# Ten stages in one kernel: the overflow branch and last scatter of the experts, and the start and gate order of two second mixers

### What does the change do?

1. *End of the experts.* The register load and the branch come ahead of the last expert's scatter on TensorE and VectorE. TensorE then waits until the packed outputs are stored, and multiplies both blocks without a wait between them, into banks 3 to 6, signalling each half of 512 channels; VectorE adds by halves, and norms block 0 between. ScalarE squares each half as it is added, scales block 0 and turns its eight chunks before it squares block 1. The copy at L1731 goes. The code not taken uses another weight buffer (WO, the room of GS).
2. *Second mixers by block.* Block 0 is transposed ahead of the last two down products of the feed-forward before, and turned by ScalarE in `squares`, as for a feed-forward; the gains are computed in that stage too. The projections go in the order PROJ2 (slice, block), in banks PBANK2: slices 0 and 1 for block 0, then block 1's transposes, the gate rows (banks 6 and 7) and block 1's turning, then slices 0 and 1 for block 1, then slice by slice.
3. *Gates.* Five instead of four gates stand ahead of the transposes of the grouped queries, the fifth in bank 7; groups 0 to 7 have (0,2,1,2,1,1,1,1); the second one of group 1 uses bank 6. The halved gate bias is computed at the stage's start.
4. *Norm of the differential output.* VectorE's `norm_od` is cut in two: the reduction and root (`rms_od`) stand behind the loop over the groups, the two multiplications behind the scaling of group 7 and the copies of group 6. TensorE transposes the weights of group 7 and multiplies the values of group 6 before `turn_o`, not after; ScalarE copies accordingly.

```diff
+        PROJ2 = ((0, 0), (1, 0), (0, 1), (1, 1), (2, 0), (2, 1), (3, 0), (3, 1), (4, 0), (4, 1))
+        PBANK2 = (0, 3, 1, 2, 0, 3, 1, 2, 0, 3)
+        WO = GS[:, :, :].rearrange("p a n -> p (a n)")
...
-                rg.plan(("win", st, f), s_pj(st, 2 * f + 2))
+                rg.plan(("win", st, f), s_pj(st, PROJ2.index((f, 1)) + 1))
...
-                    if b == 0 and STAGES[(st + 1) % 10] in ("ffn1", "ffn2"):
+                    if b == 0 and st + 1 < len(STAGES) and STAGES[st + 1] in ("ffn1", "ffn2", "mix2"):
                         turned(st + 1, 0, range(8))
...
-                e.wait_ge(*s_xm(st, 17))
                 for b in range(2):
-                    square(b, 0)
-                    square(b, 1)
-                scale(st + 1, 0)
-                turned(st + 1, 0, range(8))
-                scale(st + 1, 1)
+                    for h in range(2):
+                        e.wait_ge(*s_xm(st, 14 + 2 * b + h + 1))
+                        square(b, h)
+                    scale(st + 1, b)
+                    if b == 0:
+                        turned(st + 1, 0, range(8))
...
+                for n, (i, b) in enumerate(PROJ2):
+                    if n == 2:
+                        turned(st, 1, (0, 1, 4, 5))
+                        gate_rows(st, 6)
...
-                for u in range(4):
-                    gate(u, u)
+                for u in range(5):
+                    gate(u, (0, 1, 2, 3, 7)[u])
...
-                    for _ in range((0, 2, 1, 2, 1, 2, 1, 1)[i]):
-                        gate(u)
+                    for k in range((0, 2, 1, 2, 1, 1, 1, 1)[i]):
+                        gate(u, 6 if (i, k) == (1, 1) else 7)
...
+                elif st + 1 < len(STAGES) and STAGES[st + 1] == "mix2":
+                    gains(st + 1, *mod_of(st + 1))
...
                 ahead(st + 1)
-                scatter(7, 0)
-                scatter(7, 1)
                 n = e.value_load(MOSTI[0:1, 0:1], min_val=0, max_val=S)
                 with e.If(n > CAP):
                     overflow(st, g3)
-                e.tensor_copy(SM[:, 121:122], SM[:, 120:121]).then_inc(s_xm.sem, 1)
                 for b in range(2):
+                    for h in range(2):
+                        xh = X[:, b, h * 512:h * 512 + 512]
+                        e.wait_ge(*s_sct(st, 14 + 2 * b + h + 1))
+                        e.wait_ge(*s_xm(st, 13 + b))
+                        e.tensor_tensor(xh, xh, PS[:, 3 + 2 * b + h, :], ADD).then_inc(s_xm.sem, 1)
                     norm(st + 1, b)
...
-                    if i == 6:
-                        norm_od()
+                rms_od()
                 post(7)
                 copies(6)
+                norm_od()
                 copies(7)
...
-                        if h == 1 and f == last - 1 and STAGES[(st + 1) % 10] == "ffn2":
+                        if h == 1 and f == last - 1 and st + 1 < len(STAGES) and STAGES[st + 1] in ("ffn2", "mix2"):
                             turn_block(st + 1, 0)
...
-                scatter(7, 0)
-                scatter(7, 1)
                 e.wait_ge(*s_most(st, 1))
                 n = e.value_load(MOSTI[0:1, 0:1], min_val=0, max_val=S)
                 with e.If(n > CAP):
                     overflow(st)
+                e.wait_ge(*s_yc(st, 8))
+                scatter(7, 0)
+                scatter(7, 1)
...
+                    elif n == 2:
+                        turn_block(st, 1)
+                        gate_rows(st, l, 5, 6)()
+                        e.wait_ge(*s_xta(st, 12))
+                        e.wait_ge(*s_xtv(st, 4))
+                    elif n >= 4:
+
+                        i0, b0 = PROJ2[n - 4]
+                        e.wait_ge(*(s_pjv if b0 else s_pja)(st, i0 + 1))
...
                 gate(14)
+                turn_p(7)
+                values(6)
                 e.wait_ge(*s_od(st, 1))
                 e.wait_ge(*s_ex(st, 7))
                 for b in range(2):
                     turn_o(b)
-                turn_p(7)
-                values(6)
                 gate(15)
                 values(7)
```

More of the change, by code:

```diff
@@ L1045, in overflow @@
                         e.activation(EH[:, 0, 0, :], PS[:, 3, :], ACT.Sigmoid).then_inc(s_osig, 1)
-                e.wait_ge(s_oadd, 32)
             def mix2(st, l):
[L1049 to L1054, removed]
+                for n, (i, b) in enumerate(PROJ2):
+                    if n == 2:
+                        turned(st, 1, (0, 1, 4, 5))
+                        gate_rows(st, 6)
+                    if b == 0:
+                        c1 = min(512, 2304 - 512 * i)
+                        e.wait_ge(*s_pj(st, n + 1))
+                        e.activation(PR[:, 512 * i:512 * i + c1], PS[:, PBANK2[n], 0:c1], ACT.Copy).then_inc(s_pja.sem, 1)
                 e.wait_ge(*s_lamr(st, 1))
@@ L1137, in mix2 @@
                 by_channels(0)
+                copies(7)
                 for b in range(2):
                     turned_o(b)
-                copies(7)
                 gate(u + 1)
@@ L1214, in gains, with turned @@
                                        in1=VC[:, 0, row:row + 8], op0=ADD, op1=MUL).then_inc(s_scale.sem, 1)
[L1216 to L1219, removed]
+            def turned(st):
+                for c in (2, 3, 6, 7):
+                    if c == 2:
+                        e.wait_ge(*s_xtp(st, 4))
+                    dst = XT[:, c, P:2 * P]
+                    if st == 1:
+                        e.tensor_scalar(dst, turn_bank(st, 1, c), gain_of(st, c), None, MUL).then_inc(s_xtv.sem, 1)
+                    else:
+                        e.tensor_scalar(dst, turn_bank(st, 1, c), gain_of(st, c), shift_of(st, c), MUL,
+                                        ADD).then_inc(s_xtv.sem, 1)
             def t_sum(st, j, n):
@@ L1282, in ffn @@
             def ffn(st, F, finish):
[L1283 to L1291, removed]
+                turned(st)
                 a11, a21, a12, a22 = (XT[:, 4 * k:4 * k + 4, b * P:b * P + P] for k in range(2) for b in range(2))
@@ L1773, in mix2 @@
                 lam_init = 0.8 - 0.6 * float(np.exp(-0.3 * l))
[L1774 to L1778, removed]
+                turned(st)
+                bg = ROWS["b_gate_2"][1] + 16 * l
+                e.tensor_scalar(HBIAS, VC[:, 0, bg:bg + 16], 0.5, None, MUL).then_inc(s_hb.sem, 1)
+                for n, (i, b) in enumerate(PROJ2):
+                    if b == 1:
+                        c1 = min(512, 2304 - 512 * i)
+                        e.wait_ge(*s_pj(st, n + 1))
+                        e.tensor_copy(PR[:, 2304 + 512 * i:2304 + 512 * i + c1], PS[:, PBANK2[n], 0:c1]).then_inc(s_pjv.sem, 1)
                 lp = LP[:, l, :].rearrange("p (a d) -> p a d", d=64)
@@ L2494, in mix2 @@
             def mix2(st, l):
-                turn(st, gate_rows(st, l, 5))
-                for i in range(5):
+                for n, (i, b) in enumerate(PROJ2):
                     c1 = min(512, 2304 - 512 * i)
@@ L2499, in mix2 @@
                     wt = rg.view(key, 8, c1)
-                    e.wait_ge(*rg.landed[key])
-                    for b in range(2):
-                        if i >= 2:
-                            e.wait_ge(*(s_pjv if b else s_pja)(st, i - 1))
-                        elif i == 0 and b == 1:
-                            e.wait_ge(*s_xtv(st, 4))
-                            e.wait_ge(*s_xta(st, 4))
-                        for c in range(8):
-                            if i == 0 and b == 0:
-                                xt_ready(st, c)
-                            w = mm(PS[:, (2 * i + b) % 4, 0:c1], XT[:, c, b * P:b * P + P], wt[:, c, :], c == 0, c == 7)
-                        w.then_inc(s_pj.sem, 1)
+                    if b == 0:
+                        e.wait_ge(*rg.landed[key])
+                    if n == 1:
+                        e.wait_ge(*s_xta(st, 8))
+                    elif n == 2:
[6 more added lines that the diff above has]
+                        e.wait_ge(*(s_pjv if b0 else s_pja)(st, i0 + 1))
+                    for c in range(8):
+                        if n == 0:
+                            e.wait_ge(*s_xta(st, c + 1))
+                        w = mm(PS[:, PBANK2[n], 0:c1], XT[:, c, b * P:b * P + P], wt[:, c, :], c == 0, c == 7)
+                    w.then_inc(s_pj.sem, 1)
                 def turn_q(k, lo):
@@ L2537, in gate @@
                         e.wait_ge(*s_k(st, 2))
+                    elif B == 6:
+                        e.wait_ge(*s_k(st, 8))
                     elif u > 4:
```

52 lines of the change are left out of this document (24 added, 28 removed).

### What does the profiler show before the change?

How to read it: one execution, slowest core, us unless ns; L and a number is a source line. 1 busy time by engine, 2 the same in 40 slices (tenths; PEclk the granted TensorE clock), 3 DMA queues, 4 the chain that set the end, 5 groups by cost and what they waited for, 6 DMA issues and landing times.

```text
span 3004.8 us, 40650 instructions
## 1 busy us (share of the span) xinstructions
PE 2868.5 (95%) x17806; PEld 1762.1 (59%) x17806; DVE 1248.0 (42%) x2259; ACT 420.4 (14%) x1055; POOL 152.6 (5%) x221
## 2 busy tenths in 40 slices
PE   7699999789999999999998899999999999989998
PEld 5468776443333333333333777476877887566876
DVE  4847775731000000100001676153676776163544
ACT  4430003430000000000000100131100100131100
POOL 6200004200000000000000000000000000000000
PEclk9899999889999999999999899999999999999999
DMA  7237764217999999999998685423775774513542
GB/s 226 85 112 266 266 234 149 110 56 263 379 368 391 365 384 364 377 388 354 364 389 317 211 267 187 140 107 112 243 263 181 267 266 161 175 56 127 169 160 85
DMA packets 266316, 704.99 MB, mean 235 GB/s; under 512 B 9286, under 2 KB 132439, under 8 KB 241556
## 3 DMA queue, kind: packets, MB, share of 16 engines
q1 hardware_dynamic: 225072, 622.39, 56.6%
q10 hardware_dynamic: 38036, 75.61, 7.1%
q0 software_dynamic: 3024, 4.31, 0.5%
HBM read 698.07 MB, written 1.05 MB: 233 GB/s over the span
## 4 chain that ended last, share of the span: by engine, by line
PE 86%; DVE 8%; DMA 3%; ACT 1%; issue 1%; DVEq 0%; POOL 0%; SPq 0%; ACTq 0%
PE PS L1941 84%; DMA ring<-in_moe_w_up_dram 2%; DVE PS L1449 1%; DMA ring<-in_w_in_dram 1%; PE PS L2379 1%; PE PS L2209 0%; PE PS L2588 0%; PE PS L1977 0%; DVE SM L1834 0%; DVE R L1427 0%; DVE SM L1576 0%; DVE GS L1502 0%; DVE PS L1831 0%; DVE R L1424 0%; ACT R L937 0%
## 5 line engine op out<-in xcount | busy, mean ns | idle before, releaser
L1941 PE MATMUL PS<-ring,R 128*32 128x256 f32 (+2 forms) x3616 | 711.2, 489 | 0.6 <-ACT R L989 0.6
L1941 PEld LDWEIGHTS PS<-ring,R 128*32 128x32 f32 (+2 forms) x3616 | 287.1, 137 | 385.4 <-issue 354.0
L1941 PE MATMUL PS<-XT,ring 128*128 128x128 f32 (+1 forms) x2624 | 398.2, 310 | 9.8 <-ACT GS L1081 9.1
L1941 PEld LDWEIGHTS PS<-XT,ring 128*128 128x128 f32 x2624 | 365.1, 194 | 65.2 <-issue 33.8
L1941 PE MATMUL PS<-ring,GS 128*64 128x384 f32 (+4 forms) x2176 | 305.0, 527 | 0.8 <-ACT XT L1009 0.8
L1941 PE MATMUL PS<-ring,KZ 128*64 128x512 f32 (+3 forms) x2048 | 302.3, 543 | 1.8 <-DMA ring<-in_moe_w_up_dram 1.6
L1941 PEld LDWEIGHTS PS<-ring,GS 128*32 128x32 f32 (+1 forms) x2176 | 103.3, 122 | 197.1 <-issue 191.9
L1941 PE MATMUL PS<-R,ring 128*128 128x128 f32 x1856 | 216.7, 275 | 0.0
L1941 PEld LDWEIGHTS PS<-ring,KZ 128*64 128x64 f32 (+1 forms) x2048 | 99.4, 123 | 198.8 <-issue 190.4
L1941 PEld LDWEIGHTS PS<-R,ring 128*128 128x128 f32 x1856 | 211.9, 192 | 0.0
L1723 DVE TENSOR_TENSOR QT<-QT,PS 128x1536 f32<-128x1536 f32 (+1 forms) x16 | 24.9, 1554 | 440.4 <-PE PS L1941 440.4
(11 more groups left out here) (349 smaller groups left out, 2665.8 us busy)
## 6 DMA issues: line engine op xcount, KB each, us to landing
ring<-in_moe_w_gate_dram SPq DMA_DIRECT2D x32, 2048.0 KB, 11.2
ring<-in_moe_w_up_dram SPq DMA_DIRECT2D x32, 2048.0 KB, 11.3
ring<-in_moe_w_down_dram SPq DMA_DIRECT2D x32, 2048.0 KB, 10.7
ring<-in_moe_w_gate_dram SPq DMA_DIRECT2D x32, 1536.0 KB, 11.2
ring<-in_moe_w_up_dram SPq DMA_DIRECT2D x32, 1536.0 KB, 6.6
ring<-in_moe_w_down_dram SPq DMA_DIRECT2D x32, 1536.0 KB, 8.7
ring<-in_ffn_wg_dram SPq DMA_DIRECT2D x44, 1024.0 KB, 5.5
ring<-in_ffn_wu_dram SPq DMA_DIRECT2D x44, 1024.0 KB, 8.1
```

The source lines that it names most:

```text
L1941: return e.matmul(o, lhsT, rhs, start=first, stop=last)
```

### How long did it take before?

| | |
|---|---|
| median of 3 runs | 3005.47 us (3000.11 to 3005.77) |
| profiled execution, its own time | 3006.69 us |
| its span, first to last instruction | 3004.8 us |
| mean granted TensorE clock | 0.976 |
| TensorE matmul busy | 2868.5 us (95%), 17806 instructions |
| VectorE, ScalarE, GpSimd busy | 1248.0, 420.4, 152.6 us |
| stage 3, experts | about 654 to 1665 us |
| stage 5, first second mixer | about 1886 to 2119 us |
| stage 8, other second mixer | about 2551 to 2784 us |

### What was expected?

TensorE was taken as the bound, at 86% of the span. Gains of 8.4 (experts' end), 17.8 (first second mixer) and 18.2 (other) make 44.4 us, so 2962.3 for the profiled execution and a median of 2961, range 2952 to 2973.

### Did it help?

The kernel now needs 1.6% less time.

The changed kernel takes **2955.55 us** (median of 4 runs, 2951.62 to 2958.71) where the kernel before took 3005.62 beside it: ratio 0.9835, 95% interval 0.9814 to 0.9855, so 50 us faster. Forecast were 2961, with a range of 2952 to 2973. The profiled execution took 2958.14, its span 2956.3, at a mean granted clock of 0.982 (0.976 before).

A forecast was written before the change was run, and what follows sets the result against it.

The forecast's parts named there:

- End of the experts: Expert stage's end: scatter by halves and moved branches bring block 1's transposes 7.9 to 8.8 us earlier; 8.4 taken.
- cost 0: Expert stage's end: TensorE's branch, moved ahead of the scatter, ends at 1647, ahead of need, so costs 0 us.
- some 3: Expert stage's end: TensorE's branch ends some 3 us after the DMA engines come down from full load.
- It costs nothing there: Expert stage's end: VectorE has 7 us left before its first add for 2.82 of issue and about 1 of register work.
- rival 2: Expert stage's end: TensorE's moved branch is late and loses 2.3 us, giving 2963; chance 0.07.
- Start of the second mixers: Second mixers' start: beginning by block ends the first mixer's projections at 1952.16 against 1957.07, gain 4.9 us each.
- The transposes' cover: Second mixers' start: two projections of block 0, 13.7 us, cover block 1's norm.
- the lost half-clock stretch: Second mixers' start: the first projection lost 1.97 us at clock 0.50; the new projections show none at 0.50.
- rival 3: Second mixers' start: beginning by block doesn't act, projections keep the old order, 2 x 4.9 us lost, 2971; chance 0.05.
- Gates and attention: Second mixers' gates and attention: removed waits and slow products gain 12.9 us in the first; 0.4 more in the other.
- Rival 1: Attention groups: the softmax chain on VectorE and ScalarE becomes the bound, giving 2980, half-way 2970; chance 0.09.
- Rival 4: Second mixers: with gaps gone, the clock is granted less; 60 us of products at the lower level give 3021; chance 0.03.

The follow-up runs named there:

- c2_load_behind: Changed kernel with SyncE's second 2 MB load of the next gate and up weights behind its wait for the re-laid rows; 2956.42 us, ratio 0.9838.
- a1_tail: Kernel before the change with only the new end of the experts; 2994.58 us, ratio 0.9963.
- b4_bank7: Changed kernel with the second gate of group 1 in bank 7, not bank 6; 2967.27 us, ratio 0.9881.
- b1: Changed kernel without the register loads, branches and code for full experts on three engines; 2958.37 us, ratio 0.9851.
- b2_branch_behind: Changed kernel with register load and branch behind the last scatter (TensorE) and behind its four adds (VectorE); 2961.60 us, ratio 0.9858.
- a2_start: Kernel before the change with only the second mixers begun by block; 2993.77 us, ratio 0.9963.
- a3_gates: Kernel before the change with only the gate changes: five first, bank 6 in group 1, one less in group 5; 2986.48 us, ratio 0.9941.
- a4_norm: Kernel before the change with only the differential output's norm moved behind group 7's scaling; 2993.42 us, ratio 0.9961.
- b3_act_relay: Changed kernel with the last expert's six re-laying DMAs issued by ScalarE, not GpSimd; 2957.18 us, ratio 0.9847.

### Why was the prediction right?

**End of the experts, -8.4 forecast, -7.3 measured.** The halves, adds, squares and hand-over came out as summed: 7.96 for 8.2, and 8.05 for 8.01. One term was mis-sized, the "cost 0" for the branches moved under the DMA. Its reasoning on the branch's length held: the branch ended 2.6 to 2.9 us behind the weight loads' end at about 1642, for the forecast "some 3", and was not waited for; with the loads away it fell from 6.87 to 3.58 (c2_load_behind). "It costs nothing there" held for VectorE itself, which still idled 8.93 ahead of its first add. What was left out is that the branches are no idle cover for the re-laying: with them there under load the rows landed in 7.15, 7.53 and 6.01 (after, a1_tail, b4_bank7), without them in 5.51, with them behind in 5.58. So the term is 0.5 to 2.0 where I had 0 (6.01 to 7.53 less the 5.51 without the branches), and 1.7 in the trace of after (7.15 less 5.44). The other way, the time from the scatter to block 1's transposes shrank by 9.0 (25.01 to 16.01), the upper end of the sum (8.8) and not the 8.4 that I took between the ends; the two misses partly cancel. The sign that the prediction gave for rival 2, a scatter more than 5.4 behind the down products, did come up, but by another mechanism than rival 2's: the branch itself did not end late. That TensorE's and VectorE's branches, early and under load, delay the rows is shown as far as single traces can: the three that have them so and issue the rows from GpSimd are at 6.01 to 7.53, the four with the old end at 5.38 to 5.76, and b1, b2 and c2 between those (5.51, 5.58 and 5.62). Which of the two engines' branches it is was not tested apart; that it comes from packets of code among those of the rows is argued only: in the trace of after three such packets (on the two queues that the profile names instruction) lie between 1645 and 1646, among the last of the rows, but b4_bank7 has them too and lost just 0.5.

The Trainium skill's Runtime: NRT & Kernel Launch (Instruction fetch mechanics) says that a taken branch whose target is not held waits until a DMA has fetched it. This case is consistent with that: the branch's length went with the DMA load (6.87 us, 3.58 without); that the wait is a fetch, no run here shows. The 108 ns that the Trainium skill's Advanced Engine Details and Errata (Control Flow Timing) gives for a compare-and-branch were not met on TensorE even without the load, at 3.58 us.

**Start of the second mixers, -4.9 each, measured -5.2 and -4.5.** The transposes' cover, the lost half-clock stretch and the added gap-free transposes and gate rows came as summed; rival 3 is out.

**Gates and attention, -12.9 and -13.3, measured -13.7 and -14.8.** Part 3 was summed at 7.2 a mixer (2.1 added ahead and bank 6 within group 1's net 3.0) and gave 7.3 and 9.0; part 4 at 5.7 and gave 5.9 and 5.8. Bank 6 alone is worth 5.2, for 5.07 less 0.2. Of the excess of part 3 in the other mixer (9.0 for 7.3), 1.2 is a mis-sized term: its slow gate of group 1 took 6.62 there before, not 5.41 as in the first, and the sum had allowed 0.4 for all that the other mixer had more to lose.

```profile
2649.03 6.62 PE L1941 MATMUL PS<-XT,ring 128*128 128x256 f32 x16 [3.33 <-ACT GS L1081]
```

A length like that comes up in the first mixer too: a2_start had 6.69 there, and its attention took 99.27.

```profile
1978.10 6.69 PE L1944 MATMUL PS<-XT,ring 128*128 128x256 f32 x16 [3.33 <-ACT GS L1082]
```

Rival 1 is out by a3_gates. Rival 4 is out too: the mean clock rose from 0.976 to 0.982, and in stretches of one us both mixers of the kernel after were at 1.00 throughout (1870 to 2085, 2520 to 2760), where before they fell to 0.50 behind the waits (1894 to 1897, 1986 to 1989 and 2041 to 2043 in the first).

**Not in the forecast.** 2.2 of the 48.5 lie ahead of the last down products. a2_start, a3_gates and a4_norm have the code of before up to there and got there at 1640.36, 1637.50 and 1640.84: the profiled execution of before was late there. The last 0.9 also shows with part 1 or part 2 alone (283.86, 283.93) and not with the others, so it comes with the change. It lies at the very end: from the issue of the two output stores (SyncE) to the end of the span it is 5.3 in before, a3_gates and a4_norm and 4.4 in after, a1_tail and a2_start, and the stores land in 3.2 and 2.8 us (median); why, I have not found. Without these two, 45.4 stand against 44.4.

So the sum came out nearer than its terms: the end of the experts won 1.1 less than forecast, the mixers 2.2 more, and that they partly cancel is luck. The median of 2955.55 lies 5.5 under the forecast: 1.0 is from these terms, 3.1 from the two pieces above, and 1.4 from where the profiled executions lie among their runs (1.2 above the median before, 2.6 above it after).

### What carries over to other kernels?

The branch over code that is never needed here still cost what stood behind it on its engine, and TensorE's got shorter with the weight loads away (6.87 to 3.58 us); move such a branch to where an engine waits anyway, and then look at what shares the DMA engines with it there. The waits of this hand-ordered pipeline went one by one and added up, since each was for a resource of its own (a bank, an engine's place in the order); a kernel with one part alone shows whether that is so. When a stage moves by 1 to 2 us in a program whose runs lie 6 apart, the whole time can't tell, and pieces cut from the traces at fixed places tell more; but here the same code differed by up to 2 us in such a piece too, so take it from several executions.

### What was not expected of the hardware?

- Behind its branch VectorE stood for 4.96 us in b2_branch_behind and for 2.82 before; the compare-and-branch itself took 72 ns in both. In both kernels it went on 2.0 to 2.4 us after the weight loads' packets thinned out (by stretches of one us at about 1654.6 and 1658.6).
- TensorE's granted clock stood at 1.00 from 1653.0 to 1655.7, in the last products of the scatter and the 1.96 of idle time behind them, and at 0.50 in the products that followed (1656 to 1659). In b4_bank7 the scatter took 6.93 (6.00) and the transposes behind it 1.09 (1.86), with 1.03 of idle time between; from the scatter's start to the transposes it was 7.96 in both, since the chain leaves the scatter after block 0's products.
- One re-laying DMA cost ScalarE 1.01 us (large) and 0.76 (small) on average to issue in b3_act_relay, GpSimd 0.51 and 0.49 in the kernel after.
